# Expert passes of 112 rows instead of 128 in a two-layer hybrid attention and mixture-of-experts step

## What was changed

A pass holds 112 rows of an expert instead of 128, and up to three passes are possible instead of two (the number is still found at run time from the fullest expert). Blocks, turned rows, transposes, hidden rows and copies of the expert stage take 112 rows or columns where they took 128. Each of the up to 25 blocks is zeroed during the dense stage (17 before). The position of a row is found with one comparison for each possible further pass.

```diff
+CAP = 112
+MOST_PASSES = -(-2 * TOK // CAP)
...
-        XY = nc.dram_tensor("expert_rows", (2 * N_EXP + 1, 128, D), f32).ap()
+        XY = nc.dram_tensor("expert_rows", (MOST_PASSES * N_EXP + 1, CAP, D), f32).ap()
...
-        xe_hi = parts[:, 6 * SLOT:6 * SLOT + 1024].rearrange("p (k t) -> p k t", k=KD)
+        xe_hi = parts[:, 6 * SLOT:6 * SLOT + KD * CAP].rearrange("p (k t) -> p k t", k=KD)
...
+        def halves_of(t, f):
+
+            n = WIDE[f] // 512
+            return t[:, 0:4 * CAP * n].rearrange("p (b c) -> p b c", b=n)
+
+        def turned_banks(f):
+
+            return PS[:, 6:6 + WIDE[f] // 512, 0:4 * CAP]
...
-                            last = T(bank(2 + half, 128, a=128 * k), xr[:, 0, a:a + 128])
+                            last = T(bank(2 + half, CAP, a=CAP * k), xr[0:CAP, 0, a:a + 128])
...
-                                    last = mm3(bank(b + n), xe_hi[:, kk, :], xe_lo[:, kk, :], hi[:, k, cols], lo[:, k, cols],
+                                    last = mm3(bank(b + n, parts=CAP), xe_hi[:, kk, :], xe_lo[:, kk, :], hi[:, k, cols], lo[:, k, cols],
                                                kk == 0, kk == KD - 1)
...
-                            last = T(bank(6 + c // 4, 128, a=128 * (c % 4)), hid_e[:, 128 * c:128 * c + 128])
+                            last = T(bank(6 + c // 4, CAP, a=CAP * (c % 4)), hid_e[0:CAP, 128 * c:128 * c + 128])
...
-                                    a = 128 * (2 * i + c)
+                                    a = CAP * (2 * i + c)
...
-                                    last = mm3(bank(4 + n), t_hi[:, a:a + 128], t_lo[:, a:a + 128],
+                                    last = mm3(bank(4 + n, parts=CAP), t_hi[:, a:a + CAP], t_lo[:, a:a + CAP],
...
-                    for b in range(3 * f, min(3 * f + 3, 2 * N_EXP + 1)):
+                    for b in range(3 * f, min(3 * f + 3, MOST_PASSES * N_EXP + 1)):
                         act.dma_start(XY[b].rearrange("p (a c) -> p a c", a=8),
-                                      zeros[:, :].unsqueeze(1).broadcast_to([128, 8, 128])).then_inc(zero_put, 16)
+                                      zeros[0:CAP, :].unsqueeze(1).broadcast_to([CAP, 8, 128])).then_inc(zero_put, 16)
...
-                    A(xe_hi[:, 4 * half:4 * half + 4, :].rearrange("p k t -> p (k t)"), bank(2 + half), ACT.Copy)\
+                    A(xe_hi[:, 4 * half:4 * half + 4, :].rearrange("p k t -> p (k t)"), bank(2 + half, 4 * CAP), ACT.Copy)\
...
-                        A(t_hi[:, 0:WIDE[f]], banks(6, WIDE[f]), ACT.Copy).then_inc(Q["e_hT_hi"], 1)
+                        A(halves_of(t_hi, f), turned_banks(f), ACT.Copy).then_inc(Q["e_hT_hi"], 1)
...
-                        A(hid_e[:, 0:WIDE[f]], banks(0, WIDE[f]), ACT.Silu).then_inc(Q["e_silu"], 1)
+                        A(hid_e[0:CAP, 0:WIDE[f]], banks(0, WIDE[f], CAP), ACT.Silu).then_inc(Q["e_silu"], 1)
...
-                link(TS(c_(0, "cnt"), c_(0, "cnt"), float(TOK), 1.0, ALU.is_gt, ALU.add))
+                link(TS(c_(1, "cnt"), c_(0, "cnt"), float(2 * CAP), 1.0, ALU.is_gt, ALU.add))
+                link(STT(c_(0, "cnt"), c_(0, "cnt"), float(CAP), c_(1, "cnt"), ALU.is_gt, ALU.add))
...
-                TS(gap, pj, TOK - 0.5, float(N_EXP * TOK - TOK), ALU.is_gt, ALU.mult)
-                link(STT(rj, chosen, float(TOK), pj, ALU.mult, ALU.add))
-                link(TT(rj, rj, gap, ALU.add))
+                link(STT(rj, chosen, float(CAP), pj, ALU.mult, ALU.add))
+                for n in range(1, MOST_PASSES):
+                    link(TS(gap, pj, n * CAP - 0.5, float(N_EXP * CAP - CAP), ALU.is_gt, ALU.mult))
+                    link(TT(rj, rj, gap, ALU.add))
```

More of the change, by code:

```diff
@@ L243, in build_program @@
         ft_lo = parts[:, F_T + 1024:F_T + 2048].rearrange("p (b c) -> p b c", b=2)
-        xe_hi = parts[:, 6 * SLOT:6 * SLOT + 1024].rearrange("p (k t) -> p k t", k=KD)
-        xe_lo = parts[:, 6 * SLOT + 1024:7 * SLOT].rearrange("p (k t) -> p k t", k=KD)
+        xe_hi = parts[:, 6 * SLOT:6 * SLOT + KD * CAP].rearrange("p (k t) -> p k t", k=KD)
+        xe_lo = parts[:, 6 * SLOT + 1024:6 * SLOT + 1024 + KD * CAP].rearrange("p (k t) -> p k t", k=KD)
         t_hi = parts[:, 7 * SLOT:7 * SLOT + FE]
         t_lo = parts[:, 7 * SLOT + FE:8 * SLOT]
+        def halves_of(t, f):
[3 more added lines that the diff above has]
+            return PS[:, 6:6 + WIDE[f] // 512, 0:4 * CAP]
         cols = {}
@@ L489, in _ @@
             sp.wait_ge(Q["pass_ready"], 1)
-            passes = sp.value_load(n_pass[0:1, 0:1], min_val=1, max_val=2)
+            passes = sp.value_load(n_pass[0:1, 0:1], min_val=1, max_val=MOST_PASSES)
             with sp.Fori(1, passes * N_EXP) as it:
@@ L565, in _ @@
                         pool.dma_start(gate[:, s, j, :], MOD[l, j, s:s + 1, D * j:D * j + D].broadcast_to([128, D])).then_inc(gate_in, 16)
-            pool.wait_ge(zero_put, 16 * (2 * N_EXP + 1))
-            pool.dma_start(XY[0, :, 0:128], zeros[:, :]).then_inc(y_put, 16)
+            pool.wait_ge(zero_put, 16 * (MOST_PASSES * N_EXP + 1))
+            pool.dma_start(XY[0, :, 0:128], zeros[0:CAP, :]).then_inc(y_put, 16)
             pool.wait_ge(y_put, 16)
@@ L578, in _ @@
             pool.wait_ge(Q["pass_ready"], 1)
-            last = pool.value_load(n_pass[0:1, 1:2], min_val=N_EXP - 1, max_val=2 * N_EXP - 1)
+            last = pool.value_load(n_pass[0:1, 1:2], min_val=N_EXP - 1, max_val=MOST_PASSES * N_EXP - 1)
             with pool.Fori(0, last) as it:
                 pool.wait_ge(Q["gather_mm"], it * 2 + 2)
-                pool.dma_start(xr[:, 0, :], XY[bass.ds(it + 1, 1), :, :].rearrange("b p c -> p (b c)")).then_inc(xe_in, 16)
+                pool.dma_start(xr[0:CAP, 0, :], XY[bass.ds(it + 1, 1), :, :].rearrange("b p c -> p (b c)")).then_inc(xe_in, 16)
                 pool.wait_ge(Q["y_a"], it + 1)
                 pool.wait_ge(Q["y_d"], it + 1)
-                pool.dma_start(XY[bass.ds(it, 1), :, :].rearrange("b p c -> p (b c)"), y_e).then_inc(y_put, 16)
+                pool.dma_start(XY[bass.ds(it, 1), :, :].rearrange("b p c -> p (b c)"), y_e[0:CAP, :]).then_inc(y_put, 16)
             pool.wait_ge(Q["y_a"], last + 1)
             pool.wait_ge(Q["y_d"], last + 1)
-            pool.dma_start(XY[bass.ds(last, 1), :, :].rearrange("b p c -> p (b c)"), y_e).then_inc(y_put, 16)
+            pool.dma_start(XY[bass.ds(last, 1), :, :].rearrange("b p c -> p (b c)"), y_e[0:CAP, :]).then_inc(y_put, 16)
             pool.wait_ge(Q["y_all"], 1)
@@ L1046, in gather @@
                                 a = 512 * half + 128 * k
-                                last = mm(bank(2 + half, 128, a=128 * k), xr[:, s, a:a + 128], P[:, s, :],
+                                last = mm(bank(2 + half, CAP, a=CAP * k), xr[:, s, a:a + 128], P[:, s, 0:CAP],
                                           start=(s == 0), stop=(s == 1))
@@ L1063, in experts @@
                 wait("pass_ready", 1)
-                last = pe.value_load(n_pass[0:1, 1:2], min_val=N_EXP - 1, max_val=2 * N_EXP - 1)
+                last = pe.value_load(n_pass[0:1, 1:2], min_val=N_EXP - 1, max_val=MOST_PASSES * N_EXP - 1)
                 def expert(it, final):
@@ L1132, in expert @@
                         for s in range(2):
-                            last = T(bank(2, 128, a=128 * s), hot[:, s, :])
+                            last = T(bank(2, 128, parts=CAP, a=128 * s), hot[:, s, 0:CAP])
                         last.then_inc(Q["hot_T"], 1)
@@ L1146, in experts @@
                         wait("y_last", 2 * n + s + 1)
-                        mm(bank(2 * s + n), hotT[:, 128 * s:128 * s + 128], y_gated[s][:, 512 * n:512 * n + 512],
+                        mm(bank(2 * s + n), hotT[0:CAP, 128 * s:128 * s + 128], y_gated[s][0:CAP, 512 * n:512 * n + 512],
                            start=True, stop=True).then_inc(Q["back_mm"], 1)
@@ L1464, in experts @@
                 act.wait_ge(Q["pass_ready"], 1)
-                last = act.value_load(n_pass[0:1, 1:2], min_val=N_EXP - 1, max_val=2 * N_EXP - 1)
+                last = act.value_load(n_pass[0:1, 1:2], min_val=N_EXP - 1, max_val=MOST_PASSES * N_EXP - 1)
                 expert_x(0)
@@ L1492, in expert @@
                             act.wait_ge(y_put, it * 16 + 16)
-                            A(y_e[:, 0:512], bank(4), ACT.Copy).then_inc(Q["y_a"], 1)
+                            A(y_e[0:CAP, 0:512], bank(4, parts=CAP), ACT.Copy).then_inc(Q["y_a"], 1)
                         if final and j == AHEAD + 8:
@@ L1514, in experts @@
                 wait("hot_T", 1)
-                A(hotT, bank(2, 256), ACT.Copy).then_inc(Q["hotT_ready"], 1)
+                A(hotT[0:CAP, :], bank(2, 256, CAP), ACT.Copy).then_inc(Q["hotT_ready"], 1)
             modulation()
@@ L2067, in expert_x @@
                     k = slice(4 * half, 4 * half + 4)
-                    TT(xe_lo[:, k, :].rearrange("p k t -> p (k t)"), bank(2 + half),
+                    TT(xe_lo[:, k, :].rearrange("p k t -> p (k t)"), bank(2 + half, 4 * CAP),
```

(23 more changed lines are left out.)

## What the kernel has to compute

```python
def swiglu(x, w1, w3, w2):
    return (jax.nn.silu(x @ w1) * (x @ w3)) @ w2

def moe_ffn(x, router, w1, w3, w2):          # w1, w3: 8 x 1024 x 3584, w2: 8 x 3584 x 1024
    logits = (x @ router).astype(jnp.float32)
    top_v, top_i = lax.top_k(logits, TOP_K)  # TOP_K = 2
    wts = jax.nn.softmax(top_v, axis=-1)
    gates = jnp.sum(jax.nn.one_hot(top_i, N_EXPERTS, dtype=jnp.float32) * wts[..., None], axis=-2)
    out = jnp.zeros(x.shape, jnp.float32)
    for e in range(N_EXPERTS):
        out = out + gates[..., e:e + 1] * swiglu(x, w1[e], w3[e], w2[e])
    return out.astype(x.dtype)
```

## The kernel as it stood

| | |
|---|---|
| measured time, median of three runs | 1600.43 us |
| span of the profiled execution | 1597.1 us |
| PE matmuls, busy | 1516.1 us (95%) |
| PEld weight loads, busy | 1163.8 us (73%) |
| DVE, busy | 1164.3 us (73%) |
| ACT, busy | 917.1 us (57%) |
| chain that ended last, PE's share | 83% |
| ACT L1454 (`w_hi`) idle before it, released by PE | 218.3 us |
| DMA: moved, mean rate | 523.26 MB, 328 GB/s |

### Its profile

How to read it: one execution, slowest core, us unless ns; L and a number is a source line. 1 busy time by engine, 2 the same in 40 slices (tenths; PEclk the granted TensorE clock), 3 DMA queues, 4 the chain that set the end, 5 groups by cost and what they waited for, 6 DMA issues and landing times.

```text
span 1597.1 us, 19723 instructions
## 1 busy us (share of the span) xinstructions
PE 1516.1 (95%) x7058; PEld 1163.8 (73%) x7058; DVE 1164.3 (73%) x1222; ACT 917.1 (57%) x791; POOL 70.7 (4%) x113
## 2 busy tenths in 40 slices
PE   6898879999999788999999999999999999999998
PEld 3454447888655556788888888888888888888876
DVE  1364554444536655888888888888888888888998
ACT  1213234344232432777777777777777777777774
POOL 1510000000001000000000000000000000000200
PEclk9999989999999897999999999999999999999999
DMA  9979968865695475999999999999999999999994
GB/s 360 323 205 417 389 223 256 280 211 185 224 322 192 154 286 210 358 377 366 399 374 365 394 378 378 379 381 373 384 378 372 389 376 373 380 381 362 391 403 158
DMA packets 192825, 523.26 MB, mean 328 GB/s; under 512 B 10880, under 2 KB 71456, under 8 KB 187656
## 3 DMA queue, kind: packets, MB, share of 16 engines
q1 hardware_dynamic: 167440, 493.39, 83.3%
q0 software_dynamic: 7024, 18.63, 3.5%
q10 hardware_dynamic: 18312, 10.60, 2.3%
HBM read 505.50 MB, written 17.08 MB: 327 GB/s over the span
## 4 chain that ended last, share of the span: by engine, by line
PE 83%; DVE 6%; ACT 5%; DMA 3%; issue 3%; SPq 0%; DVEq 0%; ACTq 0%
PE PS L617 21%; PE PS L619 21%; PE PS L618 21%; PE PS L732 5%; PE PS L623 4%; DVE parts L2061 3%; PE PS L947 2%; DMA ring<-in_ada_w 2%; PE PS L698 2%; PE PS L637 1%; ACT parts L1454 1%; PE PS L762 1%; PE PS L746 1%; DMA ring<-in_w_in 1%; ACT arena L1291 1%
## 5 line engine op out<-in xcount | busy, mean ns | idle before, releaser
L2061 DVE TENSOR_TENSOR parts<-ring,parts 128x2048 fp32r<-128x2048 f32 x336 | 765.5, 2290 | 103.6 <-ACT parts L1454 100.9
L1454 ACT ACTIVATE parts<-ring 128x2048 fp32r<-128x2048 f32 x336 | 644.2, 1920 | 218.3 <-PE PS L619 218.3
L617 PE MATMUL PS<-parts 128*128 128x512 f32 x1608 | 634.6, 395 | 8.5 <-DVE parts L2061 4.1
L619 PE MATMUL PS<-parts 128*128 128x512 f32 x1608 | 628.1, 391 | 0.0
L618 PE MATMUL PS<-parts 128*128 128x512 f32 x1608 | 627.5, 390 | 0.0
L617 PEld LDWEIGHTS PS<-parts 128*128 128x128 f32 x1608 | 302.6, 188 | 76.5 <-DVE parts L2061 9.3
L619 PEld LDWEIGHTS PS<-parts 128*128 128x128 f32 x1608 | 302.4, 188 | 64.5
L618 PEld LDWEIGHTS PS<-parts 128*128 128x128 f32 x1608 | 302.9, 188 | 61.8 <-issue 0.2
L1614 DVE TENSOR_TENSOR parts<-ring,parts 128x2048 fp32r<-128x2048 f32 x33 | 75.5, 2289 | 53.0 <-PE PS L619 50.2
L732 PE MATMUL PS<-ring,xnT 128*128 128x420 f32 (+1 forms) x240 | 92.2, 536 | 0.0
L1232 ACT ACTIVATE parts<-ring 128x2048 fp32r<-128x2048 f32 x33 | 63.0, 1915 | 29.9 <-PE PS L619 29.9
(11 more groups left out here) (314 smaller groups left out, 935.1 us busy)
## 6 DMA issues: line engine op xcount, KB each, us to landing
ring<-in_moe_w SPq DMA_DIRECT2D x336, 1024.0 KB, 7.0
ring<-in_ada_w SPq DMA_DIRECT2D x40, 1024.0 KB, 7.5
ring<-in_w_in SPq DMA_DIRECT2D x32, 840.0 KB, 10.8
ring<-in_ffn_w SPq DMA_DIRECT2D x44, 512.0 KB, 5.4
ring<-in_w_out SPq DMA_DIRECT2D x16, 1024.0 KB, 8.7
ring<-in_ffn_w SPq DMA_DIRECT2D x11, 1024.0 KB, 4.8
expert_rows<-zeros ACTq DMA_DIRECT2D x17, 512.0 KB, 4.9
ring<-in_ada_w SPq DMA_DIRECT2D x16, 512.0 KB, 11.7
```

The lines of the kernel that those rows point to most:

```text
L617: mm(out, s_hi, m_hi, start=start, stop=False)
L619: return mm(out, s_lo, m_hi, start=False, stop=stop)
L1454: A(w_hi(j), slot(n), ACT.Copy).then_inc(hi_ready, 1)
L2061: TT(w_lo(j, 3), slot(W0 + j), w_hi(j).bitcast(f32), ALU.subtract).then_inc(split_done, 1)
```

## Measured

Slower: a run takes 0.6% more time than it did.

The changed kernel takes 1611.99 us (median of 18 runs, 1603.54 to 1628.44) against 1604.64 us for the kernel before, timed beside it (18 runs, 1592.41 to 1611.19). The ratio is 1.006, interval 1.004 to 1.008: 6 to 13 us slower. The longest execution of the changed kernel, 1628.44 us, was in the chip's slower state and is left out of the ratio. There was still one pass, as 336 weight pieces show.

The account below looks back on a forecast made before the run. The prediction took TensorE to set the pace in the eight experts, at 227 ns a step over 4032 steps. Its terms summed as 1600 - 7 - 1 + 1, about 1592 us, range 1560 to 1607.

Parts of the forecast that it names:

- the term for the 14 ns: Expert matmuls: 14 ns of each 227 ns step beyond streaming, if partly load, shrink by an eighth: 1.7 ns x 4032 = 7 us gained.
- one even stretch of the expert loop: Ten expert matmuls in the timeline before, read as 227 ns a step, with TensorE taken to set the pace.
- The small terms: Outside the matmul steps: 1 us taken off and about 1 us added for eight more zeroing transfers and three small VectorE operations.
- the sum: Whole kernel: 1600 - 7 - 1 + 1, about 1592 us.
- Eight more blocks zeroed: Eight more zeroing transfers, forecast to cost about 1 us together with three more small VectorE operations.
- The 1 us that the sum takes off: The -1 in 1600 - 7 - 1 + 1; copies of gathered rows were said to shrink by an eighth off the path.
- The rival of 52 us: Expert steps as load plus fixed 39 ns gap: 13 ns off each, 52 us; perhaps 25 us kept, 1575 us; no chance given.
- The rival of a second pass: An expert with more than 112 rows forces a second pass over eight experts: 915 us more, about 2510 us; about 6%.
- The rival of a narrower load that is itself slower or exposed: Expert weight loads, narrower, become slower or exposed and the kernel ends slower; about as much chance again as the 6%.

## Afterwards

### Why it became slower, where 8 us less were forecast

**The main cause.** In the experts each matmul of 512 columns now starts 231.4 ns after the one before it instead of 227.0 ns (this distance is called a step below), because its stationary operand has 112 columns and starts at multiples of 448 bytes, where it had 128 columns and started at multiples of 512. Over 492 steps an expert and eight experts that is 17 us; the intervals around the transposes gave back 5 us; the profiles show 11 us more from the first expert matmul to the last, and the runs a ratio of 1.006 (1.004 to 1.008). With everything else of the change kept and only the stationary operand put back to 128 columns in slices every 128 words (512 bytes), the step was 227.1 ns and the kernel 0.34% *faster* than before (1597.7 us, ratio 0.9966, interval 0.9942 to 0.9989).

**The step that failed: the sign of the term for the 14 ns.** The forecast was 1592 us, within 1560 to 1607, against 1600 before; 4 us of the miss are the kernel before itself, which took 1604.6 us in the paired runs, and the rest is the 0.6% loss in place of a 0.5% gain. The forecast took a step for 213 ns of streaming plus 14 ns that could be partly weight load, shrank the 14 ns by an eighth and so gained 7 us: a narrower load could only shorten the step or leave it. Measured, this term is a loss of 17 us. The load did shorten, from 188 ns at 128 columns to 175 at 112, 161 at 96 and 134 at 64, but no step got shorter with it: 231.4 ns in the changed kernel, and 229 to 233 ns at 112, 230.0 at 96 and 64 from even starts. So no run shows the 14 ns to be a share of the load that shrinks with it. The 227 ns are the lowest of several stable patterns that the stream of loads and matmuls settles in (226.7, 229, 230.0, 231.7 and 233.3 ns were seen), and which one holds depends on the operand's form and place. The width of the load was put down as a cost with a slope; it acts as a condition.

**Two conditions, each enough to lose it.** Loads of 112 columns from starts every 128 words took 230.7 ns on average, loads of 128 columns from starts every 112 words 231.4 ns, both at once 231.4; 128 columns from starts every 128 words took 227. The first condition is the width, or the number of rows that the matmul writes, which goes with it and wasn't tested apart. The second is the place against the weights that stream past: the same 128-column slices took 232.9 ns shifted by 128 bytes and 227.2 shifted by 256.

**Half of it could have been read in the trace of before.** There, in the dense stage, with 128 columns everywhere, the up projections stepped at 232.7 ns and the down projections at 227.1. The up projections' rows lay 128 bytes off their weights modulo 256, the down projections' did not; with the rows moved 96 words, so that they lay alike, three of four groups of up projections fell to 226.7 ns. It is the distance between the two operands that counts and not the rows' own address: rows that lie 96 words from an even start were fast beside weights that do so too. The forecast took one even stretch of the expert loop for TensorE's own pace, where another stage with the same three lines ran slower. That the width counts too, that trace couldn't show.

**The small terms.** The transposes were missing from the sum: the twelve intervals of an expert that hold transposes or waits fell from 7.39 to 6.74 us, 5 us in all, the only gain there was. With the operand's form put back they took 6.99 us, so some 3 us of it are the smaller transposes. The other 2 us come only with the slow steps; 1.4 of them are a shorter wait for the first hidden block (0.63 us against 0.80). Eight more blocks zeroed cost nothing that can be measured (ratio 1.0002, 0.9979 to 1.0025). The 1 us that the sum takes off has no row behind it: the copies of gathered rows, the only thing it can stand for, are put off the path in the same breath. The rival of 52 us, a step made of load and a fixed gap, is refuted by a kernel that loads only 64 columns: a load of 134 ns and still a step of 230 ns. The rival of a second pass (about 6%) didn't come about: 336 pieces again. The rival of a narrower load that is itself slower or exposed (about as much) had the right sign and not the mechanism: the load was faster, and the step was longer even so.

**What is excluded.** The clock was granted in full in the experts in both kernels (1.00 on average from 635 and from 640 us to the end). Weight transfers and the work of the other engines aren't the cause either: after the last weights had landed, at about 1589 us, the steps of the changed kernel's last six pieces were as long (231.2 to 232.8 ns), and they were as long (233 ns) in a stretch in which nothing but TensorE worked. First that stretch in a window (span; busy us and instructions of PE, PEld, DVE, ACT, POOL; clock; DMA share and GB/s), then matmuls in it:

```profile
1602.20:1604.80 2.60, 2.60 (x13) 1.92 (x12) 0.00 (x0) 0.00 (x0) 0.00 (x0) 1.00 0.00 0
```

```profile
1602.23 0.40 PE L630 MATMUL PS<-parts 128*112 128x512 f32 x1
1602.47 0.40 PE L628 MATMUL PS<-parts 128*112 128x512 f32 x1
1602.70 0.40 PE L629 MATMUL PS<-parts 128*112 128x512 f32 x1
1602.94 0.39 PE L630 MATMUL PS<-parts 128*112 128x512 f32 x1
1603.17 0.39 PE L628 MATMUL PS<-parts 128*112 128x512 f32 x1
```

Four steps take 0.94 us, and eleven in this stretch 2.56 us, 233 ns each. In the kernel before, the like stretch (from 1585.58 us, with VectorE, ScalarE and the DMA queues idle) has eleven steps in 2.49 us, 226 ns each.

**The load's own time.** In the records a load fell from 188 to 175 ns with 16 columns fewer. The Trainium skill, "TensorE: Matmul & The Clock Gate", section "LDWEIGHTS (loading the stationary operand)", gives a load time of columns over 1.2 in ns, which is 13 ns less for 16 columns fewer; the records agree with that slope, but not with the level: 188 ns at 128 columns, where an estimate by the formula is 107. Its section "Back-to-back issue gap" says that the spacing of a stream is set by load and matmul together; no run here shows a share of the load's length in it. The same page, "Weight-path perf modes — Fast Weight Load (FWL) and DoubleRow", ties a faster load to exactly 128 weights of a type other than float32. Whether that is at work behind the step is open: the step was indeed short for 128 columns, but the recorded load was longer at 128 than at 112, and the 128-column form lost the short step by a shift of 128 bytes alone.

**What stays open.** What in the engine makes the patterns, whether the columns loaded or the rows written make the first condition, and why the loads of 112 columns shifted by 64 bytes ran at 226.7 ns for twelve pieces and at 231.7 for the rest.

### What to carry to other kernels

Don't trim the stationary operand below 128 columns to save load time where the matmuls stream 512 columns each and hide their loads, as here, without timing it: the trimmed form was 2% slower in each step. If fewer rows are in use, keep loads at 128 columns in slices every 128 words and trim the transposes and copies; 112 rows to a pass in that form took 1597.7 us and 104 rows 1596.8 us, against 1604.3. When steps differ between two stages of one kernel with the same lines and shapes, compare the operands' starts modulo 256 bytes before taking either for the engine's pace.

### What the runs showed of the hardware that was not expected

- Matmuls of 512 columns, each with a load of its own, run at the full clock in stable patterns of 226.7, 229, 230.0, 231.7 or 233.3 ns a step. The same instructions can fall into different ones: with 112 columns in slices every 128 words two experts took 119.5 us and four 120.9.
- With 128 columns the step depended on the distance between the stationary slice and the moving operand modulo 256 bytes: 227.1 ns in line, 232.9 at 128 bytes off, 227.2 at 256 off; 512-byte starts aren't needed.
- A load that takes 54 ns less (134 against 188, 64 columns against 128) bought nothing: 230.2 ns a step against 227.1.
- With 112 columns the step was as long, 233 ns, while VectorE, ScalarE, GpSimd and all DMA queues were idle.
